# Closing a chunked scan in its own region, and three reorderings behind it

**Profile.** One profiled execution on the slowest core, in us unless ns is written; L12 is line 12 of the kernel. 1 busy time (PEld: TensorE's weight loads), 2 busy tenths in 40 slices (PEclk: granted clock), 3 DMA queues, 4 the chain that ended last, 5 costly groups with the idle time before them and its releaser, 6 DMA issues. The chain is left out here.

```text
span 1971.2 us, 32729 instructions
## 1 busy us (share of the span) xinstructions
PE 1872.3 (95%) x13677; PEld 1526.7 (77%) x13677; DVE 929.3 (47%) x1380; ACT 746.8 (38%) x1259; POOL 223.2 (11%) x305
## 2 busy tenths in 40 slices
PE   7999988789999999999988899999999899999998
PEld 6777777647888888778866688888888888888887
DVE  5346766554432444466357555334322663433223
ACT  6533444243421232245458544222222552222222
POOL 3012665100000000000134200000140000000000
PEclk9999999989999999999979999999999999999999
DMA  5321000003232232262100022322233123232221
GB/s 182 107 65 65 4 4 3 8 25 107 85 104 89 86 107 86 80 141 86 65 22 1 1 86 86 103 90 87 80 118 102 43 65 107 86 107 75 86 91 70
DMA packets 152069, 147.98 MB, mean 75 GB/s; under 512 B 13532, under 2 KB 149882, under 8 KB 151930
## 3 DMA queue, kind: packets, MB, share of 16 engines
q1 hardware_dynamic: 151804, 145.91, 24.1%
q10 hardware_dynamic: 126, 0.04, 0.0%
HBM read 143.84 MB, written 2.10 MB: 74 GB/s over the span
## 5 line engine op out<-in xcount | busy, mean ns | idle before, releaser
L243 DVE TENSOR_TENSOR weight_low<-weight_ring,weight_high 128x2048 fp32r<-128x2048 f32 (+2 forms) x141 | 301.1, 2135 | 484.7 <-ACT weight_high L234 484.7
L234 ACT CAST weight_high<-weight_ring 128x2048 fp32r<-128x2048 f32 (+2 forms) x141 | 249.9, 1773 | 323.0 <-PE psum L263 321.9
L261 PE MATMUL psum<-tail_operand_high,weight_high 128*128 128x512 f32 (+1 forms) x768 | 292.0, 380 | 8.1 <-DVE tail_operand_low L2762 7.4
L262 PE MATMUL psum<-tail_operand_low,weight_high 128*128 128x512 f32 (+1 forms) x768 | 289.6, 377 | 0.0
L263 PE MATMUL psum<-tail_operand_high,weight_low 128*128 128x512 f32 (+1 forms) x768 | 289.6, 377 | 0.0
L261 PE MATMUL psum<-tail_hidden_high,weight_high 128*128 128x512 f32 (+1 forms) x520 | 183.3, 353 | 2.5 <-DVE tail_hidden_low L3236 2.5
L262 PE MATMUL psum<-tail_hidden_low,weight_high 128*128 128x512 f32 (+1 forms) x520 | 182.6, 351 | 0.0
L263 PE MATMUL psum<-tail_hidden_high,weight_low 128*128 128x512 f32 (+1 forms) x520 | 182.5, 351 | 0.0
L261 PEld LDWEIGHTS psum<-tail_operand_high,weight_high 128*128 128x128 f32 x768 | 144.7, 188 | 39.9 <-DVE tail_operand_low L2762 6.6
L262 PEld LDWEIGHTS psum<-tail_operand_low,weight_high 128*128 128x128 f32 x768 | 144.7, 188 | 29.7 <-issue 0.5
L263 PEld LDWEIGHTS psum<-tail_operand_high,weight_low 128*128 128x128 f32 x768 | 144.7, 188 | 29.4
(11 more groups left out here) (433 smaller groups left out, 3147.3 us busy)
## 6 DMA issues: line engine op xcount, KB each, us to landing
weight_ring<-in_w_ff SPq DMA_DIRECT2D x32, 1024.0 KB, 5.2
weight_ring<-in_ffn_w_gate SPq DMA_DIRECT2D x22, 1024.0 KB, 5.3
weight_ring<-in_ffn_w_up SPq DMA_DIRECT2D x22, 1024.0 KB, 5.3
weight_ring<-in_ffn_w_down SPq DMA_DIRECT2D x16, 768.0 KB, 4.4
weight_ring<-in_rw_in SPq DMA_DIRECT2D x11, 1024.0 KB, 5.3
weight_ring<-in_ffn_w_down SPq DMA_DIRECT2D x16, 640.0 KB, 4.0
weight_ring<-in_attn_w_in SPq DMA_DIRECT2D x9, 1024.0 KB, 5.3
weight_ring<-in_w_out SPq DMA_DIRECT2D x4, 1024.0 KB, 5.2
```

Of the source, the lines that this page charges most:

```text
L234: act.copy(self.w_hi[:, slot, 0:n], self.ring[:, slot, 0:n]).then_inc(self.panel_high, 1)
L243: dve.tensor_tensor(self.w_lo[:, slot, 0:n], self.ring[:, slot, 0:n], self.w_hi[:, slot, 0:n], ALU.subtract).then_inc(self.panel_low, 1)
L261: pe.matmul(out, w_hi, x_hi, start=start, stop=False)
L262: pe.matmul(out, w_hi, x_lo, start=False, stop=False)
```

**Starting point.**

| what | before |
|---|---|
| median of 3 runs | 1971.36 us (1969.81 to 1973.46) |
| profiled execution, its own time | 1972.96 us |
| its span | 1971.2 us |
| TensorE busy | 1872.3 us (95%) |
| VectorE / ScalarE / GpSimd busy | 929.3 / 746.8 / 223.2 us |
| granted TensorE clock, mean | 0.984 |
| 373.00 to 389.00 us (states): TensorE busy, granted clock | 12.05 us, 0.89 |
| 389.00 to 396.00 us: TensorE busy, granted clock | 0.33 us, 0.60 |
| 396.00 to 422.00 us (output of the first mixer) | 19.33 us, 0.89 |
| 980.00 to 1112.00 us (attention) | 111.49 us, 0.88 |
| 1545.00 to 1590.00 us (pooling mixer) | 39.23 us, 1.00 |
| 1957.00 to 1972.00 us (end) | 5.57 us, 0.73 |

**Task.**

```python
def rwkv7_time_mix(h, w_in, mu, ...):
    ...
    y = delta_rule_scan(r_h, heads(decay), k_h, v_h, -kk, kk * a_h)
    mean = jnp.mean(y, axis=-1, keepdims=True)
    var = jnp.mean(jnp.square(y - mean), axis=-1, keepdims=True)
    y = ((y - mean) * lax.rsqrt(var + GN_EPS)).reshape(B, T, MIX_WIDTH)
    y = (y * lnx_g.astype(jnp.float32) + lnx_b.astype(jnp.float32)).astype(h.dtype)
    bonus = (jnp.sum(r_h * k_h * r_k, axis=-1, keepdims=True) * v_h).reshape(B, T, MIX_WIDTH)
    return (y + bonus) * g, q_mem          # g = sigmoid(gd) @ g2

# first block: x += concat(mix, mem_out) @ w_out; x += relu(rms(x) @ w_ff1)**2 @ w_ff2
# second block, for each of two layers:
#   h += rmsnorm(mixer(rmsnorm(h)))        mixer 0: attention, mixer 1: pooling
#   h += rmsnorm(swiglu(rmsnorm(h)))

d_c = tf[:, None] - cmp_end[None, :]                     # compressed branch: 31 keys
s_c = jnp.einsum('bqgrd,bngd->bgrqn', qi, kc) * scale - slopes * d_c
p_c = masked_softmax(s_c, d_c >= 0)
o_c = jnp.einsum('bgrqn,bngd->bqgrd', p_c, vc)
```

**Change tried.**

`scan_states` and `rwkv_out` become the class `Close`, whose parts are called at the end of each engine's scan program in the same region. Its gate weights are loaded into a tile of the scan once that is free; the gate products of the first two pairs are made before the states and kept in the output tile; one product with identity minus mean takes the place of the mean and the subtraction; the bias is added to the bonus on GpSimd ahead of time and their sum with the scaled pair is GpSimd's too; the pairs come in another order. The copy of the memory queries and the split of one weight panel stand in the last pair of the scan. In attention the compressed steps take the minimum off with one VectorE subtraction, one Exp covers all four tiles, VectorE sums and GpSimd scales in one instruction; the split of one panel of the output projection leaves the attention and stands at the head of the tail. In the pooling mixer ScalarE squares, scales tokens, splits and evicts in another order, and VectorE splits behind its sums. In `store_out` ScalarE copies seven of the eight half tiles, VectorE the last one, and stores follow that order.

```diff
     inv_T, rb = (two(s, [TT, CH]) for s in ("inv_T", "rb"))
     t.next_place = t.overlay
     tok = t.place("tok", [P, TT, 4, P])
+    at_ab = t.next_place
     ab, inv, x = (two(s, [TT, CH]) for s in ("ab", "inv", "x"))
+    temps = [nc.alloc_sbuf_tensor_at(f"close_{s}", [P, 2, T], F32, offset=at_ab + 4 * 2 * T * n) for n, s in enumerate(("rstd", "squares"))]
+    state = nc.alloc_sbuf_tensor_at("close_state", [P, NCH - 1, PAIRS, HD], F32, offset=at_ab + 4 * 4 * T)
     below, aks = two("below", [5, TT, CH]), two("aks", [TT, 2, CH])
     a_av, w_u = t.place("a_av", [P, 2, TT, P]), two("w_u", [TT, P])
     bank_x, bank_m, bank_t = ((e, e + 3) for e in range(3))
...
                 act_s.did("a_side", act.copy(a_av[:, :, :, 0:HD], tok[:, :, 0, :].rearrange("p q (e c) -> p e q c", e=2)))
                 if prep_next:
                     still(act, p + 1)
+                else:
+                    close.keep_memory(act)
                 keep_x(0, 3)
                 pe_s.wait(act, "av", p)
                 act_s.did("av", act.copy(a_av[:, :, :, HD:P], ps[:, 6, :].rearrange("p (e q v) -> p e q v", e=2, q=TT)))
...
                         clip(dve, p + 1)
                     if prep_next and lv == 4:
                         unit_key(dve, p + 1)
+                    if not prep_next and lv == 3:
+                        k.split_low(dve, 0, 0, len(FRONT) + 1)
                 if prep_next:
                     against(dve, p + 1)
                     bonus(dve, p + 1)
...
             with pool.Fori(0, PAIRS - 1) as p:
                 main(p, True)
             main(PAIRS - 1, False)
+            close.tables(pool)
+            close.pool(pool)
 
         @block.tensor
...
             for p in range(PAIRS):
                 main(p, p + 1 < PAIRS)
+            close.pe(pe)
+
+        @block.sync
+        def _(sp):
+            close.load(sp)
...
                 front(k, t, block, scan)
-                scan.main(block)
-        scan_states(k, slab, lw, rate, passes)
-        rwkv_out(k, slab, mix)
+                scan.main(block, Close(k, f, slab, lw, rate, passes, mix, scan.state, scan.temps, t.ar, scan))
...
-        k.load_panels(sp, k.lookahead("attn_in"))
+        k.load_panels(sp, k.lookahead("attn_in") - AHEAD + RING)
...
         if kind == "cmp":
             zc, c = cmp_z(u).rearrange("p (t n) -> p t n", t=TT), 2 * cmp_before[s] + e
             dve.tensor_tensor(zc, a.cmp_dist[:], ps[:, 3 * e if s else 6 + e, 0:TT * 32].rearrange("p (t n) -> p t n", t=TT), ALU.add).then_inc(floored, 1)
-            dve.wait_ge(floored, 2 * c + 1)
+            dve.wait_ge(floored, 3 * c + 1)
             dve.tensor_reduce(top[:, at, :], zc, AX.X, ALU.min).then_inc(floored, 1)
-            dve.wait_ge(floored, 2 * c + 2)
-
-            dve.tensor_scalar(top[:, at, :], top[:, at, :], 1e26, slope(h), ALU.min, ALU.mult).then_inc(lowered, TT)
+            dve.wait_ge(floored, 3 * c + 2)
+
+            dve.tensor_scalar(top[:, at, :], top[:, at, :], 1e26, None, ALU.min).then_inc(floored, 1)
+            dve.wait_ge(floored, 3 * c + 3)
+            dve.tensor_tensor(zc, zc, top[:, at, :].unsqueeze(2).broadcast_to([P, TT, 32]), ALU.subtract).then_inc(lowered, TT)
             return
         if s == steps.index(("fox", 0)):
...
             dve.wait_ge(scaled, u - slots + 1)
         if kind == "cmp":
+            c = 2 * cmp_before[s] + u % 2
+            dve.tensor_reduce(total[:, at, :], cmp_z(u).rearrange("p (t n) -> p t n", t=TT), AX.X, ALU.add).then_inc(clamped, 1)
+            dve.wait_ge(clamped, 2 * c + 1)
             dve.tensor_scalar(total[:, at, :], total[:, at, :], 1e-30, None, ALU.max).then_inc(clamped, 1)
-            dve.wait_ge(clamped, 2 * cmp_before[s] + u % 2 + 1)
+            dve.wait_ge(clamped, 2 * c + 2)
...
             act.wait_ge(weighted, u - slots + 1)
+        if steps[s][0] == "cmp":
+            act.wait_ge(lowered, TT * (u + 1))
+            act.activation(cmp_z(u), cmp_z(u), ACT.Exp, scale=-slope(2 * steps[s][1] + u % 2)).then_inc(exped, 1)
+            return
         for i, t in enumerate(tiles):
             act.wait_ge(lowered, TT * u + i + 1)
-            here = cmp_z(u)[:, t * 32:(t + 1) * 32] if steps[s][0] == "cmp" else z[:, at, z_at[t]:z_at[t] + (t + 1) * P]
+            here = z[:, at, z_at[t]:z_at[t] + (t + 1) * P]
             last = act.activation(here, here, ACT.Exp, bias=top[:, at, t:t + 1],
-                                  scale=-slope(2 * steps[s][1] + u % 2) if steps[s][0] == "cmp" else -1.0, accum_out=total[:, at, t:t + 1])
+                                  scale=-1.0, accum_out=total[:, at, t:t + 1])
         last.then_inc(exped, 1)
 
-    def rest(block, parts, last_panel):
+    def rest(block, parts):
...
                 for u in ahead:
                     weigh(dve, u)
-                if s == 2:
-                    k.split_low(dve, *last_panel)
             add(n_steps - 1)
...
                     scale(2 * s + 2)
                     scale(2 * s + 3)
-                if s == 2:
-                    k.split_high(act, *last_panel)
             keep(n_steps - 1)
...
-                for t in range(TT if cmp else 2):
-                    here = cmp_z(u)[:, t * 32:(t + 1) * 32] if cmp else z[:, u % slots, z_at[t]:z_at[t] + (t + 1) * P]
+                if steps[u // 2][0] == "cmp":
+                    here = cmp_z(u).rearrange("p (t n) -> p t n", t=TT)
+                    pool.tensor_tensor(here, here, weight[:, u % slots, :].unsqueeze(2).broadcast_to([P, TT, 32]), ALU.mult).then_inc(scaled, 1)
+                    continue
+                for t in range(2):
+                    here = z[:, u % slots, z_at[t]:z_at[t] + (t + 1) * P]
                     last = pool.tensor_scalar(here, here, weight[:, u % slots, t:t + 1], None, ALU.mult)
...
             act.mul(t.z[:, tile, 0:BANK], ps[:, 2 * self.pair(self.z_pairs[h][n]), :], t.by_token[:, tile:tile + 1]).then_inc(self.z_act, 1)
 
     def act_step(self, act, b):
-        if b == 1:
-            self.scale_tokens(act, 1)
-        if b == 2:
+        if b == 4:
             self.before.late_high(act, slice(1, None))
         if b >= 4:
...
                 if b == 5:
                     before.root(act, 1)
+            before.late_high(act, slice(0, 1))
             self.scale_tokens(act, 0)
-            for b in range(KT // 2):
+            for b in range(KT):
                 square(1, b)
-            before.late_high(act, slice(0, 1))
-            for b in range(KT // 2, KT):
-                square(1, b)
-                self.evict(act, 0, (b - KT // 2,))
-            self.evict(act, 0, range(KT // 2, KT))
+            self.evict(act, 0)
             self.root(act, 0)
+            self.scale_tokens(act, 1)
 
         @block.vector
         def _(dve):
             x.adds(dve, 0, lambda j: before.add(dve, 1) if j == 1 else None)
             self.sum_tokens(dve, 0)
             x.adds(dve, 1, lambda j: self.evict_z(dve, 0) if j == 1 else None)
-            before.late_low(dve, slice(0, 1))
             self.sum_tokens(dve, 1)
             self.sum_y(dve, 0)
+            before.late_low(dve, slice(0, 1))
 
 
...
             for half in range(2):
                 for b in range(4 * half, 4 * half + 4):
...
         before.root(act, 1)
-        for tile in range(TT):
-            act.wait_ge(turned, 2 * (tile // 2) + 1)
-            act.copy(t.y[:, tile, 0:BANK], ps[:, 2 * pair(tile), :]).then_inc(copied, 1)
+        for h in range(2):
+            for half in range(2):
+                act.wait_ge(turned, 2 * h + half + 1)
+                for tile in (2 * h, 2 * h + 1):
+                    if h and half and tile % 2:
+                        continue
+                    act.copy(t.y[:, tile, half * BANK:(half + 1) * BANK], ps[:, 2 * pair(tile) + half, :]).then_inc(copied, 1)
 
     @block.vector
     def _(dve):
         for h in range(2):
             x.adds(dve, h, lambda j: before.add(dve, 1) if h == 0 and j == 1 else None)
-            for n in range(2):
-                tile = 2 * h + n
-                dve.wait_ge(turned, 2 * h + 2)
-                dve.tensor_copy(t.y[:, tile, BANK:D], ps[:, 2 * pair(tile) + 1, :]).then_inc(moved, 1)
+        dve.wait_ge(turned, 4)
+        dve.tensor_copy(t.y[:, TT - 1, BANK:D], ps[:, 2 * pair(TT - 1) + 1, :]).then_inc(moved, 1)
 
     @block.sync
     def _(sp):
         done = k.output_stored
-        for tile in range(TT):
-            rows = slice(tile * P, (tile + 1) * P)
-            sp.wait_ge(copied, tile + 1)
-            sp.dma_start(k.out[0, rows, 0:BANK], t.y[:, tile, 0:BANK]).then_inc(done, 16)
-            sp.wait_ge(moved, tile + 1)
-            sp.dma_start(k.out[0, rows, BANK:D], t.y[:, tile, BANK:D]).then_inc(done, 16)
+        stored = [(2 * h + i, half) for h in range(2) for half in range(2) for i in range(2)]
+        for n, (tile, half) in enumerate(stored):
+            rows, cols = slice(tile * P, (tile + 1) * P), slice(half * BANK, (half + 1) * BANK)
```

(50 more changed lines are left out.)

77 lines of the change are left out of this document (26 added, 51 removed).

**Forecast.** The prediction took the scan's close as a serial chain on the path, and waits of TensorE and VectorE elsewhere. Gains of 12.5, 3, 3 and 2.5 us sum to 21 us, giving 1950.5 us, range 1943 to 1959.

**Effect.** Faster: a run takes 1.1% less time than it did.

| what | after |
|---|---|
| median of 4 runs | 1951.37 us (1948.88 to 1951.86) |
| kernel before beside it | 1971.74 us, median of 4 runs |
| ratio, 95% interval | 0.9893 [0.9882, 0.9905] |
| profiled execution, its own time and span | 1951.33 us, 1949.5 us |
| granted TensorE clock, mean | 0.986 |

The account below looks back on a forecast made before the run.

Parts of the forecast that it names:

- 12.5 us in the scan's close: Scan's close: chain from first add to last gate 14 us shorter, an estimated 1.5 given back in the last pair.
- 3 in attention: Attention: compressed steps lose three of four small Exps each, one panel's split leaves, VectorE gains two small operations each; 3 us.
- 3 in the pooling mixer: Pooling mixer: TensorE waits for split operands, 7.4 us over the whole tail; panel's halves behind the sums gain 3 us.
- 2.5 at the end: Output: with ScalarE copying, second half's products start about 2 us sooner, last two copies run side by side; 2.5 us.
- The forecast of 14 us: Scan's close: 4.5 us to first scale, five periods of 1.9, 3 us for last scale, sum and gate; 17 us.
- The 1.5 us to be given back in the scan's last pair: Scan's last pair: the panel split and the copy that move there cost an estimated 1.5 us.
- The period of 1.9 us: Scan's close: a pair costs about 1.9 us instead of 3.08; ScalarE's Ln, Exp and Square together take 1.87 us.
- The fewer instructions of the compressed steps: Attention: compressed steps lose three of four small Exps each, part of the 3 us counted there.
- The ways to be slower that were named: Split delays the scan's last pair, GpSimd's sums bind each pair, VectorE's additions lengthen compressed steps: 1976 us; slower 0.02.

Follow-up runs that it names:

- another run with the same order whose clock stayed up: Kernel after with the split of the output projection's second panel put back into the third attention step; 1954.85 us, ratio 0.9922 [0.9898, 0.9946].

**Why the prediction was right in its sum, and where its terms missed.**

The forecast was 1950.5 us as the sum of four gains, 12.5 us in the scan's close, 3 in attention, 3 in the pooling mixer and 2.5 at the end; 1951.4 us was measured. The main cause was seen. Two of the four terms were mis-sized in opposite directions: attention gave 3.8 us more than forecast, and the mixer 3.8 us less, as it lost 0.8. That they cancelled is luck.

**The main cause is the scan's close.** With the close alone in the kernel of before it took 1959.46 us against 1972.97, 13.5 us less, two thirds of the 20.4 us; in the traces it is 13.4 of 21.7 us, 14.6 gained in the close and 1.2 lost in the scan's last pair. In these the stretch from the scan's last copy to the output projection went from 49.8 to 35.2 us. The 14.6 us are made up so:

- 8.4 us between the first add and the first scale, 13.5 before (388.96 to 402.42) and 5.1 after (389.91 to 395.01). Before, all six adds, the end of the region, the load of the gate weights and the mean products of two pairs came ahead of it; after, the first add feeds its product at once. 5.9 us of it lie ahead of TensorE's first product (6.7 us behind the first add before, 0.8 after); moving only the load into the region before made the stretch 3.0 us shorter, about a third of the 8.4. An estimated 1.6 us is the clock. The first two mean products, four records, took 3.8 us before, with a mean granted clock of 0.60 from 389 to 396 us and 0.89 from there to 422, the first two centring products 1.96 us after, at 1.00: TensorE had stood for 7.9 us before them, and for 0.8 after. So the first mean was ready 2.1 us behind the start of its product before and 1.1 after, and the first spread took 1.76 us and 1.12. The subtraction that is gone took 0.7 us.
- 5.1 us in five periods of a pair: first to last scale 15.4 us before (402.42 to 417.84), 10.3 after (395.01 to 405.32).
- 1.1 us because the adds no longer stand behind a panel's split (1.15 us from the last state product's end to the first add before, 0.05 after), and 0.6 us in the states. These do not start earlier behind the scan's last copy (1.7 us before, 2.1 after); but their first two rounds took 2.56 and 2.69 us before, in a stretch with a mean granted clock of 0.89, and 2.16 and 2.17 after, at 1.00.
- 0.5 us back: the last pair takes 2.8 us from scale to gate where it took 2.3, since the sum is now GpSimd's (1.26 us) between two VectorE operations.

TensorE's first mean products and the first and last scale before, and the first centring products after, in the timelines of TensorE and VectorE:

```profile
395.67 3.78 PE L1425 MATMUL psum<-rwkv_slab,rwkv_out_mean_of 128*128 128x512 f32 x4 [7.86 <-DMA rwkv_out_g<-in_rw_g]
402.42 0.75 DVE L1455 SCALAR_TENSOR_TENSOR rwkv_slab<-rwkv_slab,columns_a,rwkv_out_rstd 128x512 f32<-128x512 f32 x1 [2.24 <-ACT rwkv_out_rstd L1476]
...
417.84 0.75 DVE L1455 SCALAR_TENSOR_TENSOR rwkv_slab<-rwkv_slab,columns_a,rwkv_out_rstd 128x512 f32<-128x512 f32 x1 [0.82 <-ACT rwkv_out_rstd L1476]
```

```profile
390.68 1.96 PE L1416 MATMUL psum<-rwkv_slab,front_ar 128*128 128x512 f32 x4 [0.82 <-DVE rwkv_slab L1485]
```

The forecast of 14 us was for the chain from the first add to the last gate, from 31 us to 17. That chain went from 31.2 to 18.2, 12.9 us less: 5.1 us to the first scale where 4.5 was estimated, 10.3 for the five periods instead of 9.5, 2.8 at the end instead of 3. The other 1.7 us, ahead of the first add, were not in the sum. The 1.5 us to be given back in the scan's last pair were 1.2 (25.75 to 26.94 us between the last copies of two pairs). The windows of the kernel after show the chain without holes; columns are the stretch, its length, busy time of TensorE, its weight loads, VectorE, ScalarE and GpSimd, granted clock, DMA share and GB/s:

```profile
390.70:405.00 14.30, 14.05 (x32) 5.87 (x32) 8.73 (x14) 10.77 (x18) 6.55 (x5) 1.00 0.00 1
```

**A step that was named wrongly inside it.** The period of 1.9 us was taken from ScalarE's 1.87 us for Ln, Exp and Square, as if ScalarE set it. TensorE's products were not counted. It is busy for 14.05 of 14.30 us. In the first two gaps between pairs it makes two float32 products of 0.86 us each, 1.72 us, and ScalarE takes as long, so that neither shows a wait. Where the gate product is made in the loop it makes three, 2.58 us, and ScalarE waits for it; in the last gap there are two again. The mean period is 2.06 us, near the 1.9 that was used, because three of the five gaps are short.

```profile
399.44 1.02 PE L1390 MATMUL psum<-rwkv_slab,front_ar 128*128 128x512 f32 x2
400.30 1.02 PE L1416 MATMUL psum<-rwkv_slab,front_ar 128*128 128x512 f32 x2
401.16 1.02 PE L1422 MATMUL psum<-close_squares,front_ar 128*128 128x512 f32 x2
402.02 1.02 PE L1390 MATMUL psum<-rwkv_slab,front_ar 128*128 128x512 f32 x2
```

Gate, centring and spread follow each other every 0.86 us without a gap.

**Attention: mis-sized, 3 us forecast, 6.8 between the two profiles and 5.6 over the runs with the old and the new code there** (158.3, 158.3 and 157.0 us against 151.5 and 153.0). What the forecast missed is the split of one weight panel. It was counted as some work less for ScalarE and VectorE. It was a stop: VectorE waited 2.4 us for ScalarE's half, then split for 2.3 us, and the next step's scores stood behind both; TensorE waited 5.2 us in one piece with the split put back, 0.4 without. Put back, it made the stretch 2.6 to 4.1 us longer, and 4.1 to 4.5 us from the first transpose on, where the two traces without it differ by only 0.4 us. The row for it was on the page of waits, a longest piece of 5.5 us in 15.2; the total was read and the longest piece was not. The fewer instructions of the compressed steps, on which the forecast leant, are worth 0.5 to 2.0 us, or 0.7 to 1.1 from the first transpose on: one Exp of 128 columns takes 0.31 us where four of 32 with their sums took 1.2, but in the three later steps of the four ScalarE was idle behind them for 4.5 to 5.6 us, waiting for VectorE. The Trainium skill (Perfetto Trace Analysis, Optimizing Scalar/DVE Operations) says that larger operations can raise the throughput if the engine is saturated; the trace agrees with both halves, as ScalarE's time fell and its time was not the limit here. At the tail's start the returned split cost nothing that shows: TensorE's wait there is 2.5 us before and after.

**The pooling mixer: the step that failed.** 3 us were forecast, by taking TensorE's waits for operands in the tail, 7.4 us, as something that a better order would shorten. They are 7.9 us after, and of the 7.4 only 4.6 lay in this stretch. The new order did shorten the way from the first channel product to the last token count, from 25.2 us to 23.4; which of its moves did that was not tried apart. But the new order also put the scaling of the second half's tokens, which needs the last count product and takes ScalarE from 1546.56 to 1548.35, ahead of the first operand parts; TensorE stood for 2.9 us in one piece. With that call put back between the parts it stood for 0.5 us, and the stretch took 67.0 us instead of 69.5, the kernel 1947.9 us by the median. Before, the stretch took 68.7 us. Part of this is the clock. Behind the last token count it is 43.5 us before, 46.1 after, 44.1 in another run with the same order whose clock stayed up, and 42.0 with the call put back: the call costs 2.1 us at full clock, and the low clock behind the pause 2.0 more. With 23.4 us ahead and 42.0 behind, the stretch would be an estimated 65.4 us, 3.3 less than before, so that the forecast 3 us were there to be had. The forecast followed the split and didn't follow the other call that had been moved.

**The end: 2.5 us forecast, 3.1 gained.** From the first transpose to the end it is 10.8 us instead of 13.9. The second half's products start right behind the root of the normalisation, at 1.1 us after the first transpose (1938.67 to 1939.73) instead of 3.2 (1957.25 to 1960.40), 2.1 us sooner as said. Of the other 1.0 us, 0.6 are the two last copies side by side (1.29 us for both on VectorE before, 0.69 after). Where VectorE starts on the second half, before and after:

```profile
1960.40 1.28 DVE L2748 TENSOR_TENSOR tail_mixed<-tail_mixed,tail_post_rstd 128x512 f32<-128x512 f32 x2
```

```profile
1939.73 1.29 DVE L2801 TENSOR_TENSOR tail_mixed<-tail_mixed,tail_post_rstd 128x512 f32<-128x512 f32 x2 [1.17 <-ACT tail_post_rstd L2716]
```

No run isolates this term; it is read from the traces of the kernels before and after.

**What the sum leaves out.** At 345 us the profile after is 1.4 us late, though the code up to there is the same. It is 2.9 us behind at 47 us already, since its first products ran at the low clock (the last section has the rows); 1.4 us of it come back between the scan's first and fifth pair, where the same code takes 122.4 to 123.8 us in the seven traces, all at a granted clock of 1.00; the cause of that spread is open. Whether the late start is chance or follows from the change stays open: all five profiled kernels with the new close have it, by 1.1 to 2.9 us against both without, and neither of those does.

**The ways to be slower that were named.** None came. The split in the scan's last pair cost 1.2 us, GpSimd's sums took 1.26 to 1.78 us each and held VectorE up only before the last gate, by 0.8 us, and VectorE's additions in the compressed steps didn't eat up what the others saved.

**What to carry to other kernels.**

- In a chain of small operations behind a loop, price the time to the first result apart from the period: here the first was 8.4 of 14.6 us, and it came from letting each add feed its product instead of ending all adds, then a region, then a load (3.0 us by itself).
- After shortening such a chain count the products per item on TensorE at their real spacing (0.86 us each here): the period was forecast from ScalarE's work, and in two of the five gaps TensorE's three products set it.
- Of a row of waits read the longest piece first. A piece of 5.5 us in a total of 15.2 was one panel's split standing in the wrong step, and moving it was worth more than saving three of four small instructions. When an order changes, follow every call that moved to the first product behind it.

**What the runs showed of the hardware.**

The clock of TensorE can fall or stay behind the same pause. In the kernel after, it idled 2.89 us from 1546.5, and the 24 products behind ran at 0.21 us spacing; with only the panel's split in attention moved, the same idle piece stood 4.5 us later and the products behind it ran at 0.12 us. The windows of 6.5 us from the last token count, in the kernel after and in that run, for the latter with the rest of the stretch (columns: stretch, length, busy time of TensorE, its weight loads, VectorE, ScalarE and GpSimd, granted clock, DMA share, GB/s):

```profile
1546.30:1552.80 6.50, 3.61 (x19) 3.55 (x19) 4.24 (x9) 5.09 (x10) 0.00 (x0) 0.67 0.36 125
```

```profile
1550.70:1557.20 6.50, 3.22 (x26) 2.96 (x26) 4.26 (x9) 5.03 (x10) 0.00 (x0) 1.00 0.40 139
1557.20:1594.80 37.60, 34.71 (x263) 32.59 (x262) 26.28 (x40) 20.12 (x40) 0.00 (x0) 1.00 0.22 64
```

0.67 against 1.00, where 0.5 is the level of 1.2 GHz and 1.00 that of 2.4, and 2.1 us in the whole mixer stretch (69.5 and 67.4). With the old compressed steps in attention the pause was 2.89 us again; the products behind it began at 0.12 us spacing and went over to 0.21 after 1.3 us (granted clock 0.84 in its 6.5 us). A difference of the clock stands at the start too, where no instruction differs. The timeline of TensorE at its second product behind the input's transposes, in the kernel before and after:

```profile
16.91 0.39 PE L262 MATMUL psum<-front_operand_low,weight_high 128*128 128x512 f32 x1
```

```profile
17.30 0.63 PE L262 MATMUL psum<-front_operand_low,weight_high 128*128 128x512 f32 x1
```

By 47 us the kernel after is 2.9 us behind: the first product with `head_ones`, the same line in all kernels, starts at 44.0 us before and 46.9 after. From 17 to 22 us the granted clock was 1.00 before and 0.50 after. The Trainium skill (TensorE: Matmul & The Clock Gate, What's actually happening) says that the number of slow matmuls at a kernel's start varies from run to run of the same kernel. The traces agree among the five kernels with the new close, which are the same up to there: that product starts at 45.5 to 46.9 us, with clocks of 0.50 to 0.73. The two kernels with the old close stand apart, at 44.0 and 44.4 us and 1.00, and no run shows whether that is chance.

This sets the grain of all comparisons here. The medians of two kernels that differ by 2 us say little. A stage's length in the trace repeats to 1.5 us in attention (151.5 and 153.0), and to 2.9 in the mixer's new order (67.4, 69.5 and 70.3), but to 0.1 us where the clock never fell (the mixer's old order: 68.7 us three times; the close: 35.2 us in all five kernels that have it).
